# Retention with both gate products first in three heads, all mixing behind the quarter products, and both root corrections up front

## The diff under test

In the first three heads TensorE's order becomes h11, h21, scores, d1, h22, d2, d3, d4, and then all four mixed tiles; the first head has its scores behind h22. The last head keeps its order, but its result is normalised first and then multiplied by the gate, instead of scaling the gate. The rotated q and k go to the probabilities' buffer, so that the gate's sums can stay in `sg`. The value tiles all go through PSUM banks 4 and 5, h21 of the first head too. Both root corrections are made ahead of q's rotation, and `spread` runs ahead of the first h11. The numbers of the waits follow the new order; the loads of the next q and k change places with each other's waits.

```diff
@@ -89,9 +89,17 @@
 
 
 QUARTERS = ("b11", "b21", "t1", "b22", "t2", "t3", "t4")
-HEAD_QUARTERS = ("h11", "d1", "h22", "d2", "d3", "h21", "d4")
+FIRST_QUARTERS = ("h11", "h21", "d1", "h22", "d2", "d3", "d4")
+HEAD_QUARTERS = ("h11", "h21", "d1", "h22", "d2", "d3", "d4")
+LAST_QUARTERS = ("h11", "d1", "h22", "d2", "d3", "h21", "d4")
+
+
+def quarters_of(h):
+    return FIRST_QUARTERS if h == 0 else HEAD_QUARTERS if h < RET_HEADS - 1 else LAST_QUARTERS
+
+
 BY_VECTOR = ("t2", "t4")
-HEAD_BLOCKS = [kind for h in range(RET_HEADS) for kind in (*HEAD_QUARTERS, *["own"] * (4 if h < RET_HEADS - 1 else 2))]
...
@@ -495,6 +506,14 @@
             if plan[b] == "own":
                 return holders[holder_of(*own_at[b])]
             return holders[roles[head_of(b)][{"h11": 2, "d1": 0, "h22": 1, "d2": 0, "d3": 1, "h21": 3, "d4": 0}[plan[b]]]]
+
+        def quarter_taken(kind, h, half):
+
+            return 2 * head_block(kind, h) + 1 + half
+
+        def gate_bank(h):
+
+            return 2 if h else 4
 
...
                         if more:
+                            converted("h21", h)
+                            fetch("q", h + 1)
                             converted("d3", h)
-                            fetch("q", h + 1)
                             fetch("k", h + 1)
-                            converted("h21", h)
                             fetch("o0", h)
                             if h < RET_HEADS - 2:
...
                         for half in range(2):
-                            taken = {"h11": n0 - (1 if h else 2), "d1": n0, "h22": n0 + 3 + half, "d3": n0 + 7 + half, "d4": n0 + 9 + half}
-                            if kind in taken:
-                                pe.wait_ge(unit_taken, taken[kind])
+                            behind = {"h22": "d1", "h21": "h22", "d3": "d2", "d4": "d3"}
+                            if kind == "h11":
+                                pe.wait_ge(unit_taken, n0 - (1 if h else 2))
+                            elif kind == "d1":
+                                pe.wait_ge(unit_taken, quarter_taken("h21", h, half) if 0 < h < RET_HEADS - 1 else n0)
+                            elif kind == "h21" and h < RET_HEADS - 1:
+                                if h:
+                                    pe.wait_ge(unit_taken, n0)
+                                else:
+                                    pe.wait_ge(r1_copied, 1)
+                            elif kind in behind:
+                                pe.wait_ge(unit_taken, quarter_taken(behind[kind], h, half))
+                            bank = half + (0 if kind in ("h11", "d2", "d3", "d4") else 2)
                             if kind == "h21":
-                                pe.wait_ge(v_made, 4 * h + 2)
-                            bank = half + (0 if kind in ("h11", "d2", "d3", "d4") else 2)
+                                bank = gate_bank(h) + half
                             for k in range(4):
                                 if half == 0 and k % 2 == 0:
                                     pe.wait_ge(w_lo, low(1 + k // 2))
@@ -1205,12 +1233,13 @@
                             mm.then_inc(turned, c.made(turned))
 
                     first_units(order, double=True)
+                    spread()
                     for h in range(RET_HEADS):
                         more = h < RET_HEADS - 1
                         head_quarter("h11", h)
-                        if h == 0:
-                            spread()
-                        else:
+                        if more:
+                            head_quarter("h21", h)
+                        if h:
                             head_scores()
                         head_quarter("d1", h)
                         head_quarter("h22", h)
@@ -1218,11 +1247,15 @@
                             head_scores()
                         head_quarter("d2", h)
                         head_quarter("d3", h)
+                        if more:
+                            head_quarter("d4", h)
                         pe.wait_ge(pt_ready, c.next(pt_ready, 4))
                         head_mix(h, (0, 1))
-                        head_quarter("h21", h)
+                        if not more:
+                            head_quarter("h21", h)
                         head_mix(h, (2, 3))
-                        head_quarter("d4", h)
+                        if not more:
+                            head_quarter("d4", h)
                         if more:
                             unit8(X, fresh=1, bank=0)
                             unit8(X, fresh=1, bank=1)
...
                     def value_tile_hi(h, s):
-                        act.wait_ge(unit_taken, 2 * head_block("h11", h) + 7 + s)
+                        act.wait_ge(unit_taken, quarter_taken("d2" if s < 2 else "d3", h, s % 2))
                         if h == 0:
                             act.wait_ge(sum_stored[SUM_ROW["d2" if s < 2 else "d3"]], 16)
-                        bank = (2, 3, 4, 5)[s]
-                        nc.scalar.activation(hh[:, 4 + s, :], ps[:, bank, :], ACT.Copy, scale=rc[:, s:s + 1]).then_inc(v_hi, c.made(v_hi))
+                        nc.scalar.activation(hh[:, 4 + s, :], ps[:, 4 + s % 2, :], ACT.Copy, scale=rc[:, s:s + 1]).then_inc(v_hi, c.made(v_hi))
 
                     def copy_mixed(tiles):
                         for i in tiles:
...
                         after_unit()
+                        if 0 < h < RET_HEADS - 1:
+                            after_unit()
+                            after_unit()
                         if h:
-                            scores_hi((0, 1))
+                            scores_hi(range(ST))
                         after_unit()
                         after_unit()
                         if h:
-                            scores_hi((2, 3))
-                        after_unit()
-                        after_unit()
-                        if h == 0:
+                            after_unit()
+                            after_unit()
+                        else:
+                            unit_ended()
+                            unit_ended()
                             scores_hi(range(ST))
+                            convert(2)
                         after_unit()
                         after_unit()
                         value_tile_hi(h, 0)
                         value_tile_hi(h, 1)
                         after_unit()
                         after_unit()
-                        value_tile_hi(h, 2)
-                        value_tile_hi(h, 3)
-                        copy_mixed((0, 1))
-                        after_unit()
-                        after_unit()
-                        copy_mixed((2, 3))
-                        gate_curve(h, 0)
-                        make_root()
-                        gate_curve(h, 1)
                         if more:
-                            after_unit()
-                            after_unit()
+                            value_tile_hi(h, 2)
+                            value_tile_hi(h, 3)
+                            unit_ended()
+                            unit_ended()
+                            gate_curve(h, 0)
+                            gate_curve(h, 1)
                             gate_curve(h, 2)
                             gate_curve(h, 3)
-                            scale_gate(h, range(ST))
+                            copy_mixed(range(ST))
+                            convert(2)
+                            make_root()
+                            scale_gate(h)
                             after_unit()
                             after_unit()
                             rotated_hi(qh, "q", h + 1)
                         else:
+                            value_tile_hi(h, 2)
+                            value_tile_hi(h, 3)
+                            copy_mixed((0, 1))
+                            after_unit()
+                            after_unit()
+                            copy_mixed((2, 3))
+                            gate_curve(h, 0)
+                            make_root()
+                            gate_curve(h, 1)
                             unit_ended()
                             gate_curve(h, 2)
-                            scale_gate(h, (0, 1, 2))
                             unit_ended()
                             gate_curve(h, 3)
-                            scale_gate(h, (3,))
+                        turned_hi(h)
+                        if not more:
                             convert(2)
-                        turned_hi(h)
                         if more:
                             after_unit()
                             after_unit()
@@ -1790,18 +1833,20 @@
 
                     make_root()
                     scale_far(4)
+                    make_root()
                     after_unit()
                     after_unit()
                     rotated_hi(qh, "q", 0)
+                    after_unit()
+                    after_unit()
```

(149 more changed lines are left out.)

2 lines of the change are left out of this document (added).

## The computation

```python
def _retention(h, w_in, gn_g, w_out):
    proj = h @ w_in
    q, k, v, g = jnp.split(proj, [RET_QK, 2 * RET_QK, 2 * RET_QK + RET_VW], axis=-1)
...
    q = _rope(q, pos)
    k = _rope(k, pos) * (RET_DK ** -0.5)
...
        scores = jnp.einsum('bhid,bhjd->bhij', qb, kb) * intra_decay[None]
        o_intra = jnp.einsum('bhij,bhje->bhie', scores, vb)
...
    mu = jnp.mean(o, axis=-1, keepdims=True)
    var = jnp.mean(jnp.square(o - mu), axis=-1, keepdims=True)
    o = ((o - mu) * lax.rsqrt(var + EPS)).reshape(B, S, RET_VW) * gn_g.astype(jnp.float32)
    y = (jax.nn.silu(g.astype(jnp.float32)) * o).astype(h.dtype)
    return y @ w_out
```

## Baseline

| what | us |
|---|---|
| median of three runs (1873.85 to 1878.68) | 1877.82 |
| the profiled execution | 1877.67 |
| its span | 1875.7 |
| TensorE busy | 1830.6 (98%) |
| TensorE busy in 671 to 700, score to d3 of the second head | 26.76 of 29 |
| TensorE busy in 733 to 768, turning of the second head to h11 of the third | 34.96 of 35 |
| TensorE busy in 768 to 797, score to d3 of the third head | 27.41 of 29 |
| TensorE busy in 912 to 925, turning of the last head | 8.83 of 13 |

### Profiler output for the unedited kernel

One profiled execution on the slowest core, in us unless ns is written; L12 is line 12 of the kernel. 1 busy time (PEld: TensorE's weight loads), 2 busy tenths in 40 slices (PEclk: granted clock), 3 DMA queues, 4 the chain that ended last, 5 costly groups with the idle time before them and its releaser, 6 DMA issues.

```text
span 1875.7 us, 23906 instructions
## 1 busy us (share of the span) xinstructions
PE 1830.6 (98%) x9348; PEld 1557.2 (83%) x9348; DVE 1168.3 (62%) x1859; ACT 883.9 (47%) x1370; POOL 1019.2 (54%) x447
## 2 busy tenths in 40 slices
PE   9999999999997999999899999999999999999998
PEld 7778889898886878788789898998788887888886
DVE  6987775775785635353565445457787767454546
ACT  5345343343464435353555445355666646443444
POOL 5673465474546465655538566574223336674755
PEclk9999999999998999999999999999999999999999
DMA  5222414433258556574353241403333322414221
GB/s 185 90 90 68 158 59 154 136 100 114 75 161 244 177 106 215 113 224 102 100 180 105 76 135 58 145 24 100 89 111 111 102 81 85 149 67 136 90 90 56
DMA packets 150705, 218.61 MB, mean 117 GB/s; under 512 B 4513, under 2 KB 94897, under 8 KB 150081
## 3 DMA queue, kind: packets, MB, share of 16 engines
q1 hardware_dynamic: 134880, 187.97, 30.1%
q0 software_dynamic: 8448, 16.78, 5.2%
q10 hardware_dynamic: 7264, 12.34, 2.2%
HBM read 207.59 MB, written 9.48 MB: 116 GB/s over the span
## 4 chain that ended last, share of the span: by engine, by line
PE 72%; DVE 10%; ACT 4%; POOL 4%; DMA 2%; issue 2%; ACTq 0%; DVEq 0%
PE ps L865 23%; PE ps L867 23%; PE ps L866 23%; POOL w_lo L831 4%; DMA work<-in_ret_w_in_dram 2%; ACT w_hi L1419 1%; DVE ps L2361 1%; DVE diagonals L2029 1%; DVE probs_t_lo L2810 0%; PE ps L1203 0%; DVE xl L2055 0%; DVE work L2804 0%; ACT work L1909 0%; PE ps L1293 0%; DVE work L2622 0%
## 5 line engine op out<-in xcount | busy, mean ns | idle before, releaser
L831 POOL TENSOR_TENSOR w_lo<-raw,w_hi 128x1024 fp32r<-128x1024 f32 x220 | 532.3, 2429 | 596.4 <-ACT w_hi L1419 596.3
L865 PE MATMUL ps<-xh,w_hi 128*128 128x512 f32 x1280 | 504.6, 394 | 4.2 <-DVE xl L2055 2.0
L867 PE MATMUL ps<-xh,w_lo 128*128 128x512 f32 x1280 | 499.1, 390 | 0.0
L866 PE MATMUL ps<-xl,w_hi 128*128 128x512 f32 x1280 | 498.9, 390 | 0.0
L1419 ACT ACTIVATE w_hi<-raw 128x1024 fp32r<-128x1024 f32 x238 | 247.6, 1057 | 391.6 <-PE ps L867 353.5
L865 PEld LDWEIGHTS ps<-xh,w_hi 128*128 128x128 f32 x1280 | 240.6, 188 | 58.9 <-issue 8.6
L866 PEld LDWEIGHTS ps<-xl,w_hi 128*128 128x128 f32 x1280 | 240.7, 188 | 50.6 <-issue 1.9
L867 PEld LDWEIGHTS ps<-xh,w_lo 128*128 128x128 f32 x1280 | 240.6, 188 | 50.5
L865 PE MATMUL ps<-hid,w_hi 128*128 128x256 f32 (+1 forms) x688 | 228.7, 332 | 1.9 <-DVE att_v L2764 0.9
L866 PE MATMUL ps<-hid,w_hi 128*128 128x256 f32 (+1 forms) x688 | 227.3, 330 | 0.0
L867 PE MATMUL ps<-hid,w_lo 128*128 128x256 f32 (+1 forms) x688 | 227.2, 330 | 0.0
(11 more groups left out here) (292 smaller groups left out, 3467.7 us busy)
## 6 DMA issues: line engine op xcount, KB each, us to landing
raw<-in_mlp_w_dram SPq DMA_DIRECT2D x40, 1024.0 KB, 5.4
work<-in_mlp_w_dram SPq DMA_DIRECT2D x16, 1024.0 KB, 5.7
raw<-in_ret_w_in_dram SPq DMA_DIRECT2D x12, 1024.0 KB, 5.3
raw<-in_att_w_in_dram SPq DMA_DIRECT2D x12, 1024.0 KB, 5.4
raw<-in_w_gate_dram SPq DMA_DIRECT2D x11, 1024.0 KB, 5.3
raw<-in_w_up_dram SPq DMA_DIRECT2D x11, 1024.0 KB, 5.4
raw<-in_w_in_dram SPq DMA_DIRECT2D x9, 1024.0 KB, 5.2
down<-in_mlp_w_dram SPq DMA_DIRECT2D x8, 1024.0 KB, 5.7
```

The costliest lines, as they stand in the source:

```text
L831: nc.gpsimd.tensor_tensor(half_of(wl[:, b % 2, :], b, half), half_of(source, b, half), half_of(wh[:, b % 2, :], b, half).bitcast(F32), ALU ...
L865: nc.tensor.matmul(o, a[0], b[0], start=first, stop=False, skip_group_check=True)
L866: nc.tensor.matmul(o, a[0], b[1], start=False, stop=False, skip_group_check=True)
L867: return nc.tensor.matmul(o, a[1], b[0], start=False, stop=last, skip_group_check=True)
```

## Expected

TensorE was taken to bound retention, order mattering only where a wait stands. First head -9.4 + 9 - 5, later heads +9, mixing +6 gave about +9 us, so 1887 us; range 1868 to 1899.

## Measured

Change in run time: +1.1%.

The changed kernel took 1896.9 us (median of four runs, 1896.68 to 1898.65) against 1877.11 us for the kernel before (four runs): a ratio of 1.0107 with a 95% interval of 1.0095 to 1.012. It is slower by 19.8 us. The profiled executions differ by 19.3 us in their spans (1875.7 and 1895.0).

What follows compares the result with a forecast made beforehand.

Steps and rivals of the forecast that it cites:

- d4 waits for its adding DMA, +4.5 us a head: Heads two and three: d4's sums and start come 2 to 4 us late, with slow clock about 4.5 a head, +9.
- The mixing waits for copies behind the gate curves, +2 us a head: First three heads: mixing waits for copies standing behind four gate curves of about 0.67 us, about 2 us each, +6.
- The first head gains 5.4 us ahead of its mixing and so ends 3.4 us shorter: First head before mixing: terms -9.4 + 9 - 5; its mixing then waits about 2 us.
- the start gives its 9.4 us back: First head: two removed waits gain about 9.4 us with slow clock; h22, rounded behind fourth position sum, gives that back.
- the 5 us that were to stay gained ahead of d3: First head: of the 5.15 us wait ahead of d3, about 5 us remain gained.
- The last head stays nearly as it is: Last head: its path stays nearly as long; no term in the sum.
- The strongest way to the other side, 1866 us: d4 adds land in time, h22 is held up less, only first-head gains remain; faster by over 0.3% had chance 0.25.

## Afterwards

### Why the prediction was right in its direction and wrong in its size

The kernel became slower by 19.8 us (1877.11 to 1896.9); I had forecast +9 us, 1887 (the terms add up to 9.6), and so less than half of it. The main cause of the outcome is that the new order put the quarter product d4 straight behind d2 and d3, where its weights' adding DMA was not yet done: with that DMA left out in the second and third head the changed kernel took 1883.15 us, 13.8 us less, while the kernel before took 1876.4 us without it, the same as with it. The second cause is that ScalarE ran a table load and four gate curves ahead of the copies of the mixed tiles: with two of the copies moved ahead of the curves the kernel took 1887.08 us, 9.8 us less. A third is that h22's weights were rounded behind the fourth position sum in the first head: with the rounding first it took 1893.05 us, 3.9 us less. All three edits at once gave 1870.65 us, 26.3 us less and 5.4 us under the kernel before that was measured beside them; so under these three costs the new order does hold a small gain, though not in a kernel that computes the reference, as two adds are left out.

Point by point:

- **d4 waits for its adding DMA, +4.5 us a head: right in kind, too small.** I had put the wait at 2 to 4 us, and wait and slow clock together at 4.5; with the 1.9 us that I counted for the slow clock this leaves 2.6 us of wait. The waits were 4.48 and 3.83 us, and d4 took 7.81 and 7.94 us instead of 5.44, so that the clock cost 2.4 and 2.5 us. Most of the shortfall is the wait (3.1 us in the two heads), the smaller part the clock (1.1 us). d3 and d4 of the second head together grew by 6.9 us, of the third by 6.5, so 13.4 instead of 9. The DMA needed 11.5 us from issue (699.12) to ScalarE's start (710.66). I had said that such an add takes up to 10.92 us, from the row of one other add; but in the same trace of before the add for d3's weights in the first head took 12.63 us, so that 10.92 was no bound. With the value's high parts moved ahead in ScalarE's order the kernel took 1892.72 us and d4 still waited 3.27 and 2.87 us for its weights: the DMA is the cause, and the order on ScalarE adds about 1 us of wait a head.
- **The mixing waits for copies behind the gate curves, +2 us a head: too small.** It grew from 6.80 us to 11.19, 9.57 and 9.58, so 4.4, 2.8 and 2.8, or 9.9 us instead of 6. I had named the curves and not the table load of 1.28 us ahead of them, nor that the clock would fall in the first head's mixing, where the matmuls behind the wait ran at the low clock.
- **The first head gains 5.4 us ahead of its mixing and so ends 3.4 us shorter: this is the step that failed.** Ahead of its mixing it gained 1.3 us (with the moved h21 and d4 counted at 5.44 us each), and it ended 3.0 us longer: 6.4 of the 10.8 us by which I missed. The first part, that the start gives its 9.4 us back because h22's weights are rounded behind the fourth position sum, was right: 7.74 us of wait where I had about 7 and a slow clock, and up to the scores the head is 0.7 us longer once h21's 5.44 us are taken off. The sum's place in ScalarE's order was shown as the cause, since with h22 rounded first this wait fell to 1.47 us. The part that failed is the 5 us that were to stay gained ahead of d3: only 2.2 did (the stretch from the scores' end to d3 went from 10.94 to 8.48 us, d3 itself from 7.39 to 7.66). The prediction gave no working for these 5 us. The wait ahead of d3 depends on the adding DMA for d3's weights, which is issued when h22's weights have been converted; as h22 was late, so was the add. It was issued at 585.38 instead of 579.86, and ScalarE could round at 599.10, 13.7 us later. In the kernel before the same add had taken 12.6 us with 5.15 us of wait ahead of d3, and in the run of the kernel before without the later adds, whose first head is unchanged, 11.6 us with 3.60 us of wait. The link is read from the traces; no run took this add away. The rest of the miss in this head is the mixing's 4.4 us instead of 2.
- **The last head stays nearly as it is: near.** It is 1.87 us longer. Its wait ahead of the turning went from 4.17 to 4.66 us. The kernel before without the adds, whose last head has the same code as that of the kernel before, took 81.83 us for it against 80.67, so that 1.2 of the 1.87 us lie within what unchanged code showed from run to run.
- **The strongest way to the other side, 1866 us**, needed the adds to land in time and h22 to be held up less. With the two adds left out, the copies moved and h22 first, the kernel took 1870.65 us: the first head is then 5.8 us shorter than in the kernel before (107.42 and 113.21), but it needs all three obstacles gone, and one of them is work that the kernel must do. The changed kernel with only the copies moved and h22 first, which would compute the reference, was not run.

The table load can be seen in the run with the copies moved ahead: ScalarE copied two mixed tiles and then loaded the table of the Silu function for 1.28 us, with the curves right behind it. The Trainium skill, "ScalarE: Activation LUTs", section "What ACT_TABLE_LOAD costs", gives about 1283 ns for the load, and the trace agrees (1.28 us). It gives about 1380 ns of drain beside it; here the load began at 722.13, when the copy ahead of it ended at 722.11, and the first curve at 723.42, so no drain shows at this place, and the measurement decides.

### What to carry to other kernels

When a transfer is hidden behind other work, that work is part of its schedule: before moving two stages away from between a transfer's issue and its use, count the engine time that stays in between (here 11.2 us of d2 and d3, against about 11.5 us of DMA and then the rounding and subtraction of the weights) and add the clock that is lost behind a wait. Take the longest such transfer of the trace and not the first that is found (12.63 us stood there beside 10.92), and ask what delays its issue. On an engine that runs in order, put the small step that frees another engine (a copy out of PSUM, a high part) ahead of anything that can wait or that needs another table. And where the kernel has few gaps, as in the second and third head, a reordering has little to win and much to lose: with the three obstacles gone these heads were 2.3 and 0.6 us shorter than before, with them 7.6 and 9.0 us longer.

### What the runs showed of the hardware

- The low clock that follows a short wait can cost more than half of that wait again. Behind waits of 4.48 and 3.83 us d4 took 2.4 and 2.5 us longer at the low clock (1.2 instead of 2.4 GHz; the granted clock was 0.50 from 715.5 to 719.5). In the other runs, waits of 3.27 to 4.31 us at this place were followed by a d4 that was 1.5 to 2.8 us longer, and the longer wait did not always cost more. Behind 2.51 us the mixing of the second and third head kept its full clock (9.57 and 9.58 us), but in the first head, which had waited 2.69, 0.66 and 0.98 us shortly before, the same 2.51 us were followed by the low clock (11.19 us). In the run without the two adds the same first head, with earlier waits of 2.19, 0.69 and 0.93 us, kept the full clock (9.55 us). So a single run is no safe measure of this cost.
- A DMA of 1 MB that adds from HBM into SBUF took 8.3 to 14.2 us from issue to landing: 8.4, 10.9 and 8.5 us in the second head of the kernel before and 12.6 us in its first, 8.3, 9.8 and 11.4 us in the second head of the changed one and 13.6 us twice in its first, and 14.2 us in the run with h22 rounded first. Plain loads of the same size landed in 5.1 to 6.3 us in the medians of the changed kernel's page. The adds are issued by GpSimd and these plain loads by SyncE, so the runs do not show whether the adding or the way of issue makes the difference. One row of such a DMA is no bound.
- The same store of 1 MB to HBM took 4.3 us in the changed kernel and 11.4 us in the run with h22 rounded first, where an adding DMA had been issued 2.6 us ahead of it.
